# Two past chunks multiplied before their root mean square is known, and normed afterwards

**Profile.** How to read it: one execution, slowest core, us unless ns; L and a number is a source line. 1 busy time by engine, 2 the same in 40 slices (tenths; PEclk the granted TensorE clock), 3 DMA queues, 4 the chain that set the end, 5 groups by cost and what they waited for, 6 DMA issues and landing times.

```text
span 553.3 us, 8790 instructions; the slowest of 8 cores (542.4 to 553.3 us)
## 1 busy us (share of the span) xinstructions
PE 509.0 (92%) x3596; PEld 478.1 (86%) x3596; DVE 289.0 (52%) x587; ACT 196.5 (36%) x364; POOL 151.7 (27%) x146
## 2 busy tenths in 40 slices
PE   0399899999989999999979989999999998999995
PEld 0289799999989988989969988998999988899894
DVE  0758675701783683411294771086552157887613
ACT  4374645432411121222412120032231267666541
POOL 0664040433700000105630040044330302323371
PEclk9999999999988997999997996999999999999998
DMA  8969190036300000003700050355559992200412
GB/s 237 329 204 279 49 280 0 2 77 176 110 1 1 1 1 1 1 26 95 232 11 1 0 153 1 125 158 186 177 153 237 229 235 100 77 1 1 135 57 76
DMA packets 29847, 58.31 MB, mean 105 GB/s; under 512 B 3184, under 2 KB 10992, under 8 KB 29552
## 3 DMA queue, kind: packets, MB, share of 16 engines
q1 hardware_dynamic: 29808, 57.76, 36.0%
HBM read 47.52 MB, written 6.55 MB: 98 GB/s over the span
## 4 chain that ended last, share of the span: by engine, by line
PE 80%; DVE 11%; DMA 3%; ACT 3%; issue 1%; POOL 1%; SPq 0%; DVEq 0%; POOLq 0%; ACTq 0%
PE bank L511 11%; PE bank L512 11%; PE bank L513 11%; PE bank L565 5%; PE bank L566 5%; PE bank L567 5%; PE bank L653 4%; PE bank L757 3%; PE bank L777 3%; PE bank L527 2%; PE bank L526 2%; PE bank L525 2%; DMA xtok<-in_x_tok 2%; PE bank L795 2%; PE bank L608 1%; PE bank L797 1%
## 5 line engine op out<-in xcount | busy, mean ns | idle before, releaser
L1004 POOL TENSOR_TENSOR w_lo<-w_raw,w_hi 128x512 fp32r<-128x512 f32 x80 | 104.3, 1327 | 145.8 <-ACT w_hi L838 145.7
L511 PE MATMUL bank<-w_hi,xh 128*128 128x256 f32 x224 | 65.3, 292 | 4.0 <-DVE v_lo L1086 4.0
L838 ACT CAST w_hi<-w_raw 128x512 fp32r<-128x512 f32 x80 | 47.2, 619 | 51.2 <-DMA w_raw<-in_w_all 50.8
L512 PE MATMUL bank<-w_lo,xh 128*128 128x256 f32 x224 | 64.5, 288 | 0.0
L513 PE MATMUL bank<-w_hi,xl 128*128 128x256 f32 x224 | 64.4, 287 | 0.0
L511 PEld LDWEIGHTS bank<-w_hi,xh 128*128 128x128 f32 x224 | 44.2, 197 | 4.3 <-DVE v_lo L1086 4.2
L512 PEld LDWEIGHTS bank<-w_lo,xh 128*128 128x128 f32 x224 | 44.2, 197 | 0.0
L513 PEld LDWEIGHTS bank<-w_hi,xl 128*128 128x128 f32 x224 | 44.1, 197 | 0.0
L565 PE MATMUL bank<-xh,w_hi 128*128 128x512 f32 x96 | 40.0, 416 | 2.9 <-POOL xl L1004 2.9
L566 PE MATMUL bank<-xl,w_hi 128*128 128x512 f32 x96 | 39.1, 408 | 0.0
L1009 POOL TENSOR_SCALAR ms_o<-ms_o 128x2 f32<-128x2 f32 x4 | 1.8, 446 | 136.1 <-ACT staged L922 136.1
(11 more groups left out here) (217 smaller groups left out, 1447.0 us busy)
## 6 DMA issues: line engine op xcount, KB each, us to landing
w_raw<-in_w_all SPq DMA_DIRECT2D x80, 256.0 KB, 4.9
xtok<-in_x_tok SPq DMA_DIRECT2D x16, 512.0 KB, 9.5
x_raw<-in_x_cols SPq DMA_DIRECT2D x12, 512.0 KB, 11.3
ks<-keys SPq DMA_DIRECT2D x16, 336.0 KB, 10.8
keys<-turned SPq DMA_DIRECT2D x8, 512.0 KB, 4.9
b_raw<-in_x_cols SPq DMA_DIRECT2D x2, 1024.0 KB, 12.9
qd<-turned SPq DMA_DIRECT2D x16, 128.0 KB, 3.8
tab<-in_rope SPq DMA_DIRECT2D x1, 1344.0 KB, 5.9
```

Source lines behind the costliest of these rows:

```text
L511: nc.tensor.matmul(dst, a_hi, b_hi, start=(k == 0), stop=False)
L512: nc.tensor.matmul(dst, a_hi, b_lo, start=False, stop=False)
L838: nc.scalar.copy(w_hi[slot(n)][:, ks_, :], w_raw[slot(n)][:, ks_, :]).then_inc(S["w_hi_done"], 1)
L1004: return nc.gpsimd.tensor_tensor(dst, a, b, op)
```

**Timings so far.**

| | before |
|---|---|
| median of three runs | 558.6 us (557.06 to 559.54) |
| the profiled execution | 555.13 us |
| its span, slowest core | 553.3 us (the 8 cores: 542.4 to 553.3) |
| granted TensorE clock, mean of that core | 0.965 |
| TensorE busy | 509.0 us (92%) |
| VectorE, ScalarE, GpSimd busy | 289.0, 196.5, 151.7 us |
| HBM read, written | 47.52 MB, 6.55 MB |
| chain of waits that ended last | 80% TensorE, 11% VectorE, 3% DMA, 3% ScalarE |

**Computes.**

```python
def rms_norm(x, w):
    y = x * rsqrt(mean(x * x, axis=-1, keepdims=True) + NORM_EPS)
    return y * w

u = rms_norm(h, norm_w)                       # (1, 2048, 1024)
proj = einsum('bsd,dc->bsc', u, w_in)         # (1024, 4096)
hg_q, hg_f, hg_i, hg_z, at_q, at_k, at_v, at_z = split(proj, 8, axis=-1)
f = lb + (1 - lb) * sigmoid(hg_f)             # forget gate, lb from hgrn_lb_logits
S_t = diag(f_t) S_(t-1) + (1 - f_t) outer hg_i_t
o_t = S_t^T silu(hg_q_t)                      # 4 heads of 128, normed, times silu(hg_z)
# 8 heads of dilated window attention on at_q, at_k, at_v with rope, times silu(at_z)
out = rms_norm(h + concat(o_hg, o_at) @ w_out, final_norm_w)
```

**Modification.** The columns of the first two past chunks (c < RAW) are multiplied by norm_w alone and split, and these raw columns go into the forget and input products of the first head pair. The root is applied where the results leave PSUM: ScalarE and VectorE take rstd as a scale per partition for the inputs, and VectorE multiplies the forget logits by the spread root (FS, kept in SBUF as rb) ahead of the sigmoids. The first chunk's sum of squares is made from its columns (ScalarE squares the even ones, GpSimd the odd ones, VectorE adds them, TensorE sums over the partitions with ones), and its rows are no longer loaded. The columns of both chunks are loaded again after their input products (RX) and normed and split as before for their later uses (XM, X 4 and X 5, among the steps of the last chunk), with their roots spread in bank 6 and bank 7. The diagonals move from VectorE to ScalarE, the loads of the constants from SyncE's queue to ScalarE's, the token rows get a second set of buffers, and all columns and rows are asked for at the start. The layout of the columns in DRAM has longer runs for the past chunks.

```diff
@@ -60,25 +60,22 @@
 def block_steps(p):
     g = 4 * p
-    s = [("F", p, 0, PAST), ("S", p, PAST - 1), ("F", p, 1, PAST), ("LA", p, 0), ("WD", g + 2)] + input_steps(p, PAST, [("WD", g + 3)])
-    s += [("W", g + 2), ("W", g + 3), ("WD", g + 4), ("Q", p), ("W", g + 4), ("WD", g + 5), ("Z", p)]
+    s = [("F", p, 0, PAST)] + ([("XM", 4), ("XM", 5), ("X", 4)] if p == 0 else []) + [("S", p, PAST - 1), ("F", p, 1, PAST), ("LA", p, 0)]
+    s += ([("XN",), ("X", 5, 0)] if p == 0 else []) + [("WD", g + 2)] + input_steps(p, PAST, [("WD", g + 3)])
+    s += [("W", g + 2)] + ([("X", 5, 1)] if p == 0 else []) + [("W", g + 3), ("WD", g + 4), ("Q", p), ("W", g + 4), ("WD", g + 5), ("Z", p)]
     return s
 def all_steps():
-    s = [("XT", 0), ("WD", 0), ("CD",), ("XC", 0), ("WD", 1), ("XA", 0), ("W", 0), ("X", 0), ("LB",), ("W", 1)]
-    for j in range(PAST):
-        s += [("XT", j + 1), ("XC", j + 1)]
-        if j == 0:
-            s += [("F", 0, 0, 0), ("F", 0, 1, 0), ("XA", 1), ("FE", 0, 0, 0)]
-            s += input_steps(0, 0, [("X", 1), ("T", 0, 0, 0), ("FE", 0, 1, 0)])
-        else:
-            s += [("F", 0, 0, j), ("T", 0, 1, j - 1), ("FE", 0, 0, j), ("XA", j + 1), ("F", 0, 1, j), ("S", 0, j - 1), ("T", 0, 0, j)]
-            s += [("FE", 0, 1, j)] + input_steps(0, j, [("X", j + 1)])
-    s += [("T", 0, 1, PAST - 1)]
-    s += [("XN",)] + block_steps(0)
+    s = [("CD",), ("X0",), ("WD", 1), ("XC", 1), ("XT", 1), ("XC", 2), ("XT", 2), ("XC", 3), ("XT", 3), ("F", 0, 0, 0), ("F", 0, 1, 0)]
+    s += [("W", 1), ("LB",), ("SS",), ("I", 0, 0, 0), ("XD", 0), ("RAW", 1, 0), ("RB", 0), ("FS", 0, 0), ("RAW", 1, 1), ("FE", 0, 0, 0)]
+    s += [("I", 0, 0, 1), ("IE", 0, 0), ("RX", 0), ("XA", 1)]
+    s += [("F", 0, 0, 1), ("T", 0, 0, 0), ("FS", 1, 0), ("FE", 0, 1, 0), ("I", 0, 1, 0), ("XD", 1), ("RB", 1), ("T", 0, 1, 0), ("FS", 0, 1), ("FE", 0, 0, 1)]
+    s += [("XA", 2), ("F", 0, 1, 1), ("S", 0, 0), ("XD", 2), ("XM", 2), ("X", 2), ("T", 0, 0, 1), ("FS", 1, 1), ("FE", 0, 1, 1), ("I", 0, 1, 1), ("IE", 0, 1), ("RX", 1)]
+    s += [("F", 0, 0, 2), ("T", 0, 1, 1), ("FE", 0, 0, 2), ("XA", 3), ("F", 0, 1, 2), ("S", 0, 1), ("T", 0, 0, 2), ("FE", 0, 1, 2)]
+    s += input_steps(0, 2, [("XD", 3), ("XM", 3), ("X", 3)]) + [("T", 0, 1, 2), ("XD", 4), ("XD", 5)]
+    s += block_steps(0)
     s += [("W", 5), ("L", 0, 0), ("LE", 0, 0), ("LL", 0, 0), ("F", 1, 0, 0), ("FE", 1, 0, 0)] + input_steps(1, 0)
     s += [("M", 0, 0), ("LA", 0, 1), ("T", 1, 0, 0), ("L", 0, 1), ("I", 1, 1, 0), ("F", 1, 1, 0), ("FE", 1, 1, 0), ("F", 1, 0, 1), ("T", 1, 1, 0), ("FE", 1, 0, 1), ("U", 0, 0)]
@@ -126,6 +123,9 @@
 LAST_USE.update({8: ("V", 0, 5), 9: ("ZA", 0, 1), 10: ("K", 0, 2), 11: ("QA", 0), 12: ("K", 1, 2), 13: ("QA", 1), 14: ("V", 1, 5), 15: ("ZA", 1, 1)})
 FREE_AFTER = {n + 2: step for n, step in LAST_USE.items()}
 FREE_AFTER.update({18: ("SC", 7), 19: ("SC", 15)})
+NORMS = (0, 1, 2, 3, 0, 1)
+RAW = 2
+SCALED = [s for s in STEPS if s[0] == "FS"]
 F_PAST = [s for s in STEPS if s[0] == "F" and s[3] < PAST]
 KT_USES = [s for s in STEPS if s[0] in "TM"]
 ROPED = [s for s in STEPS if s[0] in ("K", "QA")]
...
@@ -225,7 +227,11 @@
         r0 = Room(L_AT, L_AT + 6 * CHUNK + 7 * HALF + 4 * GC)
         xtok = [r0.take(f"xtok{t}", [D]) for t in range(4)]
-        xsq, diag = r0.take("xsq", [D]), r0.take("diag", [4, P])
+        xsq = r0.take("xsq", [D])
+        xtok_odd = [at(f"xtok_odd{t}", BH_AT + D * t, [D]) for t in range(4)]
+        squares_ = at("squares", L_AT, [KT, CHUNK])
+        diag_a, diag_b = at("diag_a", KTB_AT, [4, P]), at("diag_b", STAGED_AT, [4, P])
+        rb = staged.rearrange("p (c a) -> p c a", c=RAW)
         r2 = Room(PHASE, LIMIT)
...
@@ -381,9 +388,26 @@
             return n % 2 if n < 18 else n - 16
-        def x_low_done(c, k):
-            return S["xl_odd_done" if k % 2 else "xl_even_done"], KT // 2 * c + k // 2 + 1
+        def x_low_done(n, k):
+            return S["xl_odd_done" if k % 2 else "xl_even_done"], KT // 2 * (n - RAW) + k // 2 + 1
+        def use_of(p, c):
+            return c + 4 if p and c < RAW else c
+        def diag_of(n):
+            return diag_b if n == 5 else diag_a
+        def norm_bank(n):
+            return bank[7] if n < RAW or n == 5 else bank[6]
+        def raw_squares(i):
+            return squares_[:, PIECE * i:PIECE * i + PIECE, :]
+        def tok_buffer(c, t):
+            return (xtok, xtok_odd)[c % 2][t]
         def walk(handlers):
             for step in STEPS:
@@ -405,19 +429,33 @@
                     sp.dma_start(w_raw[slot(n)][:, ks_, :], w_all[n, :, ks_, :]).then_inc(w_landed[slot(n)][i], 16)
             def x_rows(c):
-                if c >= 1:
-                    sp.wait_ge(S["sq_done"], 4 * c)
                 for t in range(4):
-                    sp.dma_start(xtok[t][:, :], x_tok[c, t]).then_inc(tok_landed[t], 16)
+                    if c >= 2:
+                        sp.wait_ge(S["sq_done"], 4 * (c - 2) + t + 1)
+                    sp.dma_start(tok_buffer(c, t)[:, :], x_tok[c, t]).then_inc(tok_landed[c % 2][t], 16)
+            def x_past(c, ks_):
+                return x_cols[c].rearrange("p (s k a) -> p s k a", s=2, k=KT)[:, :, ks_, :]
+            def first_columns():
+                for i in range(PIECES):
+                    ks_ = slice(PIECE * i, PIECE * i + PIECE)
+                    sp.dma_start(x_raw[:, :, 0, ks_, :], x_past(0, ks_)).then_inc(raw_landed[i], 16)
+                    sp.dma_start(w_raw[0][:, ks_, :], w_all[0, :, ks_, :]).then_inc(w_landed[0][i], 16)
             def x_columns(c):
                 for half in range(2):
                     ks_ = slice(4 * half, 4 * half + 4)
                     if c < PAST:
                         for s in range(2):
-                            sp.dma_start(x_raw[:, s, c, ks_, :], x_cols[c, :, ks_, s, :]).then_inc(xT_landed[c][half], 16)
+                            sp.dma_start(x_raw[:, s, c, ks_, :], x_past(c, ks_)[:, s]).then_inc(xT_landed[c][half], 16)
                     else:
-                        sp.dma_start(b_raw[:, ks_, 0:CHUNK], x_cols[c, :, ks_].rearrange("p k s a -> p k (s a)")).then_inc(xT_landed[c][half], 16)
+                        sp.dma_start(b_raw[:, ks_, 0:CHUNK], x_cols[c].rearrange("p (k a) -> p k a", k=KT)[:, ks_, :]).then_inc(xT_landed[c][half], 16)
+            def columns_again(c):
+                sp.wait_ge(S["i_mm"], 2 * (c + 1))
+                x_columns(c)
             def inputs_placed(p, j):
...
@@ -536,13 +568,30 @@
                 if n is not None and k % PIECE == 0:
                     pe.wait_ge(S["w_ready"], PIECES * n + k // PIECE + 1)
-            def norms(c):
-                pe.wait_ge(S["diag_done"], 4 * (c + 1))
-                if c >= 1:
-                    pe.wait_ge(S["u_done"], KT * c)
+            def row_norms(n):
+                pe.wait_ge(S["diag_done"], 4 * (n + 1))
+                if n == 1:
+                    pe.wait_ge(S["rb_kept"], 1)
+                elif n == 5:
+                    pe.wait_ge(S["rb_kept"], 2)
+                elif n > RAW:
+                    pe.wait_ge(S["u_done"], KT * (n - RAW))
                 for t in range(4):
-                    last = nc.tensor.matmul(bank[6][:, t * P:t * P + P], ones[:, :], diag[:, t, :], start=True, stop=True)
+                    last = nc.tensor.matmul(norm_bank(n)[:, t * P:t * P + P], ones[:, :], diag_of(n)[:, t, :], start=True, stop=True)
                 last.then_inc(S["rb_mm"], 1)
+            def sum_of_squares():
+                pe.wait_ge(S["ss_added"], 1)
+                for t in range(4):
+                    last = nc.tensor.matmul(bank[7][:, t:t + 1], squares_[:, 0, t * P:t * P + P], ones[:, 0:1], start=True, stop=True)
+                last.then_inc(S["ss_mm"], 1)
+            def x_wait(p, c, k):
+                if p == 0 and c < RAW:
+                    pe.wait_ge(S["raw_lo"], KT * c + k + 1)
+                else:
+                    pe.wait_ge(*x_low_done(use_of(p, c), k))
             def forgets(p, z, j):
@@ -551,14 +600,16 @@
                 if first and z == 0:
                     return
-                if j > 0:
+                if p == 0 and 0 < j <= RAW:
+                    pe.wait_ge(S["f_scaled"], SCALED.index(("FS", z, j - 1)) + 1)
+                elif j > 0:
                     pe.wait_ge(S["f_read"], F_PAST.index(("F", p, z, j - 1)) + 1)
                 elif p > 0:
                     pe.wait_ge(S["fb_read"], nth("LA", p - 1, z) + 1)
                 for k in range(KT):
                     w_wait(4 * p if j == 0 and 0 in heads else None, k)
-                    if p == 0 and 0 in heads:
-                        pe.wait_ge(*x_low_done(j, k))
+                    if 0 in heads and (p == 0 or j < RAW):
+                        x_wait(p, j, k)
                     for head in heads:
                         (a_hi, a_lo), (b_hi, b_lo) = w_of(4 * p, slice(P * head, P * head + P))(k), x_of(j, k)
```

(167 more changed lines are left out.)

14 lines of the change are left out of this document (5 added, 9 removed).

**After the run.** Run time went up by 1.8%.

The changed kernel takes 568.71 us in the median of 4 runs (566.36 to 569.92), the kernel before 558.01 us (557.06 to 559.54): a ratio (of the means) of 1.0184, 95% interval 1.0143 to 1.0225. It became slower by 10 to 11 us. In the experiments further down cores 4 to 7 had a lower granted clock in most runs of every kernel, the one before too, so there each kernel is told by the mean span of cores 0 to 3, leaving out one run of the last kernel in which cores 2 and 3 had it as well.

A forecast was written before the change was run, and what follows sets the result against it. TensorE was taken as the limit once started, so early gains reach the end nearly whole. 15 us gained - 2.5 for spreads - 4 for waits gave 8.5 to 9.5 us less: 549 us, range 541.5 to 556.

The forecast's parts named there:

- The start: Before and in the first forget pair: first product at about 8.5 us, pair done at about 23.5, 15 us gained.
- Landing: First chunk's 3 MB of columns and weights at 239 GB/s: first 0.75 MB piece at about 5 us, last about 14.5.
- Splitting: First chunk, per piece: ScalarE about 2.5 us, VectorE about 3 us with low parts of 0.74; landing paces, engines nearly.
- the third chunk's diagonal: Third chunk's norm follows squares, root and diagonal behind an extra scaling of the forget logits: 2 us of new wait.
- the last gate from raw logits: Third chunk's norming, 9 us of VectorE, precedes the last scaled forget gate; TensorE has about 12 us of work: 2 us more.
- More spreads: On TensorE, two further spreads and the small product for sums of squares, 8 + 4 matmuls: about 2.5 us given back.
- The second norming, forecast as hidden: Under the last chunk's products, norming both early chunks again and loading 4 MB twice should be hidden, VectorE and ScalarE half idle.
- a way to lose: VectorE's repeated norming delays gates and levels and, with reloads, costs more than the start gains: about 563 us; slower 0.06.

The follow-up runs named there:

- the last kernel: Changed kernel without second norming, with one of eight column squares and no sums, third chunk's squares one gap earlier, 10 filling matmuls: 545.4 us on cores 0 to 3.

**Why the prediction was wrong.**

Forecast was a kernel 9 us faster, measured one 10 to 11 us slower (568.7 against 558.0 us). In what follows the start is the time up to the end of the first pair of forget products, the past chunks' stage runs from there to the last past chunk's end, then come the last chunk and the second head pair; points in time are means of cores 0 to 3. A kernel with one thing left out or moved is compared with the changed kernel run again, by the mean span of the same cores, with a standard error of about 1 us.

**The start.** The forecast let the first pair of products begin at 8.5 us and end at 23.5, 15 us earlier than before. It began at 15.9 and ended at 35.2, 2 us earlier than the 37.3 of before. This is the step that failed, in two terms: the first product came 7.4 us later than forecast, and from there the pair took 19.3 us instead of 15.

- *Landing.* The first transfers were priced at the 239 GB/s that the kernel before moved in its first 14 us, first piece at 5 us. It landed at 9.3 to 11.9 us (8 cores); from 2 to 10 us core 1 moved 109 GB/s, the kernel before 254. ScalarE's first table load (1.28 us), hidden ahead of the first token rows before, now stood behind the piece. The Trainium skill (ScalarE: Activation LUTs, What ACT_TABLE_LOAD costs) gives a load the same 1.28 us.
- *Splitting.* VectorE's work per piece was priced at about 3 us, with 0.74 us for a low part. That price came from an instruction that reads one operand from PSUM. The new one reads two tensors from SBUF while GpSimd works there too, and took 1.60 us, and 0.745 us when GpSimd was idle; the sum of squares took 2.2 us. So a piece cost 5.4 us, and once the first piece was there VectorE, not the transfer, set when the pair ended. The kernel before had such a low part too, 0.69 us alone and 1.2 beside GpSimd. With seven of the eight squares and all sums left out the low parts fell to 1.13 us in the mean, 0.74 where GpSimd was idle, the pair ended 5.7 us earlier (6.7 us were left of it at 283 us), and cores 0 to 3 finished 10.0 us earlier. The pair still ended at 29.4: the other 6 us against the forecast are the late landing and the table load.

**New waits in the past chunks' stage.** Two waits of 2 us each were forecast, at the third chunk's diagonal and at the last gate from raw logits. Both came, 3.4 us and 1.5 to 2.7 us, so the mechanism was right and the size a little small. The first alone was worth 6.2 us at the end: with ScalarE's squares of that chunk put one gap earlier, nothing else changed, the wait was gone and the stage 5.3 us shorter.

**The clock.** The forecast counted a wait as its length. Behind waits of 1.9 to 3.4 us TensorE was granted 1.2 GHz instead of 2.4 for 3.4 us each, three times in the first 100 us, on all 8 cores; in the kernel before the granted clock is 1.00 up to 150 us. (Its very first matmuls, for some 3 to 4 us, come 0.43 us apart and not 0.23 in both kernels.) Each stretch costs 1.7 us more where TensorE is the limit. With 33 matmuls into an idle bank put into those gaps the granted clock stayed at 1.00 on all 8 cores and the kernel was 5.0 us faster, 2.8 of them there by 287 us. The fall is not certain: with the wait for the diagonal gone, the other one, now 2.7 us, was followed by it on 2 of 8 cores. The Trainium skill says of this (TensorE: Matmul & The Clock Gate, What's actually happening) that the gate opens and closes with how busy the array has lately been; the filled gaps agree.

**More spreads.** 2.5 us were forecast for two further spreads and the product that sums squares (12 matmuls at the forecast's 0.3 us would make 3.6). They took 0.9 to 1.2 and 1.05 us apiece, about 3 us: near. Only one of the spreads falls in the past chunks' stage; the two that follow the last chunk's first product wait in a row, 2.2 us.

**The second norming, forecast as hidden.** VectorE did hide it, and here the forecast put at nothing what was not nothing: it delayed GpSimd's split of a weight, and TensorE waited 1.5 us for that; with the two spreads the last chunk's stage became 3.7 us longer. Taken out, the stage was 35.9 us, as before the change, and the four cores finished 9.7 us earlier, of which about 5 can be found in the stages up to 290 us. The forecast had named a way to lose: this norming holds back the gates behind it, and the kernel stands at 563 us. It is a part of the loss and not its body: the 9 us of the past chunks' stage stayed when it was taken out.

**The main cause** of the measured outcome: an early start that was worth 2 us instead of 15, and behind it a past chunks' stage that is 9 us longer. Against the forecast the start lost 5.7 us to VectorE, whose low parts, with both tensors in SBUF, ran beside GpSimd at half their speed (1.60 against 0.745 us each) and had the sums of squares between them; the other 6 or so are left for first transfers that landed late and a table load behind them, which were not tried by themselves. The stage holds, on the core where it was added up, 4.7 us of net new waits, 3.3 us of half clock behind them and 0.9 us of a spread. The last chunk adds 3.7 us, the second head pair 3 us, nearly all of it half clock (7.9 us lost between 130 and 280 us against 5.1 before; what brought it was not tried). -2.2 + 9.1 + 3.7 + 3.1 = 13.7 us at 290 us, and 15 us at the end of the four cores. With the squares, the second norming, the misplaced wait and the clock's fall all taken out, the kernel ended 17.9 us earlier, at 545.4 us and 2.8 ahead of the kernel before. What stays open: why the first transfers ran at 109 instead of 254 GB/s (packets there held about 2 KB, 0.82 MB in 416, instead of about 3.4, 2.03 MB in 596, and small loads came in beside them from ScalarE's queue), why the clock fell behind some waits and not behind others as long; and some 4 us by which leaving out the second norming moved the time behind 290 us (two profiles of the changed kernel differ there by 4.8).

**What to carry to other kernels.**

Price an instruction from a row that has its operands in the same memories and the same neighbours at work: a VectorE instruction with both tensors in SBUF cost 0.745 us alone and 1.60 beside GpSimd, and the row with an operand in PSUM (0.74) did not tell. A row's mean can hide two prices: the low part of the kernel before, 825 ns, was three of 0.69 us and one of 1.2. When work is taken from in front of a kernel, list what each in-order queue now does ahead of the next handover: one set of squares placed a step late on ScalarE cost 5 to 6 us of the 15. On a kernel whose TensorE hardly paused, price a new pause of 2 us or more between its length and its length plus the slow stretch that may follow (1.7 us here).

**What the runs showed that was not expected.**

- In the first profile of the changed kernel the granted clock fell to one half three times in the first 100 us of each core, behind waits of 1.9 to 3.4 us and for 3.4 us each time, and not behind the wait of 1.5 us at 143 us; in the kernel before it did not behind one of 1.4. With the third chunk's squares moved it did not fall behind a wait of 2.7 us on 6 of 8 cores, and with the column squares left out it stayed low for 6.8 us behind a wait of 3.4 on 5 of 8 cores.
- Filling such gaps with useless matmuls made the kernel 5.0 us faster (standard error about 1).
- GpSimd suffers with VectorE: its first weight split, with VectorE still idle, took 1.26 us, and most of those beside VectorE's two-input work 1.7, some 2.2.
- The opening rate of the transfers halved (109 against 254 GB/s between 2 and 10 us) while their engines were busy 0.54 to 0.98 of the time in stretches of 2 us, against 0.79 to 1.21.
